# A hybrid gMLP and attention decoder step: K/V projection and context rows first, scores at the first gating chunk, layer-norm rstd by Newton steps, two y stores

**Profiler page.** One profiled execution on the slowest core, in us unless ns is written; L12 is line 12 of the kernel. 1 busy time (PEld: TensorE's weight loads), 2 busy tenths in 40 slices (PEclk: granted clock), 3 DMA queues, 4 the chain that ended last, 5 costly groups with the idle time before them and its releaser, 6 DMA issues.

```text
span 225.1 us, 6345 instructions; the slowest of 8 cores (222.6 to 225.1 us)
## 1 busy us (share of the span) xinstructions
PE 208.9 (93%) x2708; PEld 203.7 (91%) x2708; DVE 177.6 (79%) x353; ACT 146.5 (65%) x254; POOL 18.1 (8%) x34
## 2 busy tenths in 40 slices
...
GB/s 149 293 310 325 336 330 340 321 338 339 345 347 328 348 313 306 307 342 310 215 310 310 339 348 329 342 338 344 339 341 328 303 296 345 326 324 139 3 0 95
DMA packets 11596, 66.06 MB, mean 294 GB/s; under 512 B 1301, under 2 KB 2606, under 8 KB 4272
## 3 DMA queue, kind: packets, MB, share of 16 engines
...
## 4 chain that ended last, share of the span: by engine, by line
PE 53%; DVE 20%; DMA 13%; ACT 6%; SPq 3%; issue 2%; DVEq 0%; ACTq 0%
PE PS L852 15%; DMA W<-in_w_all 13%; DVE Wl L551 12%; PE PS L857 12%; PE PS L859 11%; PE PS L858 11%; ACT Wh L328 3%; DVE cc L796 3%; SPq L259 1%; ACT Pm L401 1%; PE PS L930 1%; PE PS L967 1%; PE PS L944 1%; DVE Gl L807 1%; DVE G L802 1%
## 5 line engine op out<-in xcount | busy, mean ns | idle before, releaser
L551 DVE SCALAR_TENSOR_TENSOR Wl<-W,Wh 128x2048 f16<-128x2048 f32 x39 | 88.3, 2284 | 5.9 <-ACT Wh L328 5.8
L328 ACT ACTIVATE Wh<-W 128x2048 f16<-128x2048 f32 x39 | 74.0, 1902 | 8.2 <-DMA W<-in_w_all 8.1
L852 PE MATMUL PS<-H,W 128*128 128x131 f32 (+1 forms) x608 | 71.2, 275 | 0.7 <-DMA W<-in_w_all 0.7
L852 PEld LDWEIGHTS PS<-H,W 128*128 128x128 f32 x608 | 69.4, 189 | 1.2 <-DMA W<-in_w_all 0.9
L857 PE MATMUL PS<-Hh,Wh 128*128 128x131 f16 x336 | 59.9, 223 | 1.9 <-DVE Wl L551 1.6
L859 PE MATMUL PS<-Hh,Wl 128*128 128x131 f16 x336 | 59.9, 221 | 0.0
L858 PE MATMUL PS<-Hl,Wh 128*128 128x131 f16 x336 | 59.9, 220 | 0.0
L857 PEld LDWEIGHTS PS<-Hh,Wh 128*128 128x128 f16 x336 | 32.6, 97 | 2.6 <-issue 2.4
L858 PEld LDWEIGHTS PS<-Hl,Wh 128*128 128x128 f16 x336 | 33.2, 99 | 0.1
L859 PEld LDWEIGHTS PS<-Hh,Wl 128*128 128x128 f16 x336 | 32.4, 97 | 0.0
L857 PE MATMUL PS<-Gh,Wh 128*128 128x131 f16 x176 | 31.1, 223 | 0.3 <-DVE Wl L551 0.3
...
## 6 DMA issues: line engine op xcount, KB each, us to landing
...
```

The costliest lines, as they stand in the source:

```text
L328: A(Wh[:, s % NH, :], W[:, c % NW, :], ACT.Copy, scale=W_UP).then_inc(hi_done, 1)
L551: STT(Wl[:, s % NH, :], W[:, SPLIT[s] % NW, :], W_UP, Wh[:, s % NH, :], ALU.mult, ALU.subtract)\
L852: return MM(out, W[:, c % NW, blk(i)], x, start=first, stop=last)
```

**Timings so far.**

| what | value |
|---|---|
| time, median of 3 runs | 228.41 us (227.62 to 243.88) |
| the profiled execution: its time, its span on the slowest core | 226.82 us, 225.1 us |
| spans of the 8 cores | 222.6 to 225.1 us |
| TensorE (PE) busy | 208.9 us, 93% |
| VectorE (DVE) busy | 177.6 us, 79% |
| ScalarE (ACT) busy | 146.5 us, 65% |
| PE busy in 80 to 120, 120 to 160, 160 to 200 us | 37.16, 38.95, 39.65 us |
| DVE busy in the same | 35.02, 38.88, 38.98 us |
| bytes moved | 66.06 MB, 294 GB/s over the span |

**Reference program.**

```python
h = rms_norm(x, g_mix)                       # D = 1024, one layer
z = h @ w_in                                 # columns u | v | q | k | v_att | gate_A | gate_B
u, vg = gelu(z_u), layer_norm(gelu(z_v))
y_a = u * (tril(w_s) @ vg + b_s)             # within 128-position chunks, 8 channel groups
q, k = rotary(q), rotary(k)
y_b = sink_softmax(banded(q @ k.T) / 8) @ v_att   # window 128: own block and the block before
x = x + (sigmoid(gate_A) * (y_a @ w_pa) + sigmoid(gate_B) * (y_b @ w_pb)) @ w_o
z = rms_norm(x, g_ffn) @ w_up                # 1024 -> 6144
c = causal_depthwise_conv3(z)
x = x + (gelu(c[:3072]) * c[3072:]) @ w_down
y = rms_norm(x, g_final)
```

**Change tried.** The K/V chunk becomes chunk 0 and the context rows are loaded right behind it; rope and attention rows come earlier too. K and V are computed from rows that have the gain but not yet the rstd (`H0`), and the rstd is put in afterwards, in the rope factors and in the V copy. Q follows, then V is transposed, the first gMLP v chunk runs, and the scores of prompt and sample stand behind it rather than behind u. The transposes of gelu(v) move behind the first gate chunk. Gelu of u is taken straight from PSUM. The rstd of the layer norm is made on VectorE by a bit shift and three Newton steps, where ScalarE took Ln and Exp. There are 22 warm-up products for 28. Chunk 9 is split in place of chunk 5, and both plans are new. The output y leaves in two stores from one queue, not in four from two.

```diff
-WARM_UP = 28
...
-C_Q, C_KV, C_GV, C_U, C_GB, C_GA = 0, 2, 3, 5, 7, 11
+WARM_UP = 22
...
+C_KV, C_Q, C_GV, C_U, C_GB, C_GA = 0, 1, 3, 5, 7, 11
 C_PB, C_PA, C_O, C_UP, C_DN = 15, 17, 19, 23, 47
...
-WHOLE = tuple(range(C_U)) + (6, 7, 8, 9) + (C_O,) + tuple(C_UP + j for j in UP_WHOLE) + (CHUNKS - 1,)
+WHOLE = tuple(range(C_U)) + (5, 6, 7, 8) + (C_O,) + tuple(C_UP + j for j in UP_WHOLE) + (CHUNKS - 1,)
 SPLIT = [c for c in range(CHUNKS) if c not in WHOLE]
...
-HI_PLAN = (0, 1, 0, 0, 0, 0, 0, 0, 0, 0, 0, 1, 1, 1, 0, 1, 0, 2, 1, 0, 0, 0, 0, 1, 2, 0, 1, 1, 0, 0,
-           0, 2, 0, 1, 1, 1, 0, 2, 0, 0, 1, 1, 0, 0, 1, 1, 0, 1, 0, 0, 1, 1, 1, 1, 1, 1, 0, 0, 1, 1,
-           2, 3, 0, 0, 1, 0, 0, 0)
-LO_PLAN = (1, 0, 0, 0, 0, 0, 0, 0, 3, 0, 1, 1, 0, 0, 4, 0, 0, 0, 0, 0, 1, 0, 2, 0, 0, 1, 2, 0, 1, 1,
-           1, 0, 1, 1, 0, 0, 1, 0, 1, 0, 1, 0, 1, 1, 1, 1, 1, 0, 1, 0, 1, 0, 2, 4, 0, 0, 2, 0, 0, 0)
+HI_PLAN = (0, 0, 0, 0, 0, 0, 0, 0, 3, 0, 0, 0, 0, 0, 3, 1, 0, 2, 0, 0, 1, 1, 0, 1, 0, 1, 0, 1, 1, 0,
+           1, 1, 0, 1, 1, 0, 1, 0, 1, 0, 1, 1, 1, 0, 1, 0, 0, 1, 1, 1, 0, 2, 0, 1, 0, 1, 7, 0, 0, 0,
+           0, 0, 0, 0, 0)
+LO_PLAN = (0, 0, 1, 1, 0, 0, 2, 0, 0, 2, 0, 1, 2, 0, 0, 1, 0, 1, 0, 0, 2, 0, 0, 1, 2, 0, 0, 2, 0, 1,
+           0, 1, 1, 0, 1, 0, 1, 1, 0, 0, 1, 1, 1, 0, 1, 1, 0, 1, 1, 0, 1, 4, 3, 0, 0, 0, 0, 0)
...
@@ -264,16 +265,16 @@
             .then_inc(x_in[1], 16)
         sp.dma_start(W[:, 0, 0:CH // 2], w_first[0]).then_inc(w0_in, 16)
         sp.dma_start(W[:, 0, CH // 2:CH], w_first[1]).then_inc(w_in[0], 16)
+        sp.dma_start(Xp[:, :, :], x_prev).then_inc(x_in[2], 16)
         load_w(1)
+        sp.dma_start(ropesb[:, :, :], rope).then_inc(rope_in, 16)
         load_w(2)
-        sp.dma_start(Xp[:, :, :], x_prev).then_inc(x_in[2], 16)
         load_w(3)
-        sp.dma_start(ropesb[:, :, :], rope).then_inc(rope_in, 16)
+        sp.dma_start(attsb[:, :], att_rows).then_inc(att_in, 16)
+        sp.dma_start(attE[:, :], att_ex).then_inc(attE_in, 16)
         load_w(4)
         sp.dma_start(lnrow[:, :], lnv).then_inc(lnv_in, 16)
         load_w(5)
...
-        for i in (0, 2):
+        for i in range(2):
             sp.wait_ge(y_rdy, i + 1)
-            sp.dma_start(y[:, 2 * i:2 * i + 2, :], X[:, 2 * i:2 * i + 2, :]).then_inc(stored, 16)
-        sp.wait_ge(stored, 16 * 12)
+            sp.dma_start(y[:, 4 * i:4 * i + 4, :], X[:, 4 * i:4 * i + 4, :]).then_inc(stored, 16)
+        sp.wait_ge(stored, 16 * 10)
...
             A(sq1[:, 4 * i:4 * i + 4, 0:T], X[:, 4 * i:4 * i + 4, :], ACT.Square).then_inc(sq_done, 1)
         act.wait_ge(eps_set, 1)
-        norm_root(1, slice(0, T), 7)
-        act.wait_ge(h_rdy, 1)
-        A(Hh[:, :, :], H[:, :, :], ACT.Copy, scale=X_UP).then_inc(h_hi, 1)
         act.wait_ge(x_in[2], 16)
         A(sq1[:, :, T:TK], Xp[:, :, :], ACT.Square).then_inc(sq_done, 1)
+        norm_root(1, slice(0, T), 7)
...
+        norm_root(2, slice(T, TK), 6)
+        act.wait_ge(w_used, C_KV + 1)
+        swap(lambda r: Ksw[r, :], lambda r: PS[r, 2, 0:TK]).then_inc(k_swap, 1)
+        act.wait_ge(h_rdy, 1)
+        A(Hh[:, :, :], H[:, :, :], ACT.Copy, scale=X_UP).then_inc(h_hi, 1)
         act.wait_ge(w_used, C_Q + 2)
         swap(lambda r: Qsw[r, :, :],
              lambda r: PH[r, 0:2, :, 0:T].rearrange("p b h c -> p (b h) c")).then_inc(q_swap, 1)
-        norm_root(2, slice(T, TK), 6)
         hi()
-        act.wait_ge(w_used, C_KV + 1)
-        swap(lambda r: Ksw[r, :], lambda r: PS[r, 2, 0:TK]).then_inc(k_swap, 1)
-        A(Vt[:, 0:T], PS[:, 3, 0:T], ACT.Copy).then_inc(v_ev, 1)
         hi()
-        nc.scalar.preload_act_table_set(GELU_TANH)
-        hi()
-        act.wait_ge(w_used, C_GV + 2)
-        A(gvT[:, :, :], PH[:, 4:6, :, 0:T].rearrange("p b h c -> p (b h) c"), ACT.Gelu_apprx_tanh).then_inc(gv_rdy, 1)
...
         def softmax(g):
...
+
         softmax(0)
-        act.wait_ge(nmr_rdy, 1)
-        for i, (n, bank, v) in enumerate(((P, 0, vn), (EX, 5, vnE))):
...
         hi()
         softmax(1)
+        hi()
         act.wait_ge(nmE_done, 1)
         A(Pe[:, :], Pe[:, :], ACT.Exp, scale=SCALE, bias=stE[:, 1:2], accum_out=stE[:, 3:4])
         A(stE[:, 4:5], stE[:, 2:3], ACT.Exp).then_inc(expE_done, 1)
         nc.scalar.preload_act_table_set(GELU_TANH)
+        act.wait_ge(w_used, C_GV + 2)
+        A(gvT[:, :, :], PH[:, 4:6, :, 0:T].rearrange("p b h c -> p (b h) c"), ACT.Gelu_apprx_tanh).then_inc(gv_rdy, 1)
         hi()
 
+        def take_u(i):
+            act.wait_ge(w_used, C_U + i + 1)
+            A(U[:, 2 * i:2 * i + 2, :], PH[:, 6 + i, :, 0:T], ACT.Gelu_apprx_tanh, scale=back(C_U + i)).then_inc(u_rdy, 1)
+
...
+        take_u(0)
+        hi()
+        take_u(1)
+        hi()
         for i in range(KT):
             gate(i)
...
             hi()
-            if 1 <= i <= KVH:
-                probs(i - 1)
+            if i < KVH:
+                probs(i)
+                hi()
+            if i == 2:
+                act.wait_ge(nmr_rdy, 1)
+                for i, (n, bank, v) in enumerate(((P, 4, vn), (EX, 5, vnE))):
+                    A(v[:, :], PS[0:n, bank, :], ACT.Identity, scale=lnr[0:n, 2, i:i + 1], bias=lnr[0:n, 3, i:i + 1])\
+                        .then_inc(vraw, 1)
                 hi()
...
+        for i in range(2):
+            t = slice(4 * i, 4 * i + 4)
+            dve.wait_ge(x_in[2], 16)
+            TT(H0[:, t, T:TK], Xp[:, t, :], colsb[:, 0, t].unsqueeze(2).broadcast_to([P, 4, P]), ALU.mult).then_inc(gp_rdy, 1)
         dve.wait_ge(sq_done, 3)
         link(TT(sq1[:, 0:4, T:TK], sq1[:, 0:4, T:TK], sq1[:, 4:8, T:TK], ALU.add))
         link(TT(sq1[:, 0:2, T:TK], sq1[:, 0:2, T:TK], sq1[:, 2:4, T:TK], ALU.add))
         TT(ssum[:, T:TK], sq1[:, 0, T:TK], sq1[:, 1, T:TK], ALU.add).then_inc(ss_done, 1)
-
-
+        norm_rstd(1, slice(0, T), 7)
+        dve.wait_ge(h0_rdy, 2)
+        TT(H[:, :, :], H0[:, :, 0:T], rstd_over(KT), ALU.mult).then_inc(h_rdy, 1)
+        norm_rstd(2, slice(T, TK), 6)
         dve.wait_ge(rope_in, 16)
-        TT(ropeq[:, :, :], ropesb[:, :, 0:T], rstd_over(2), ALU.mult).then_inc(rq_rdy, 1)
-        cos, sin = (ropeq[:, i:i + 1, :].broadcast_to([P, GRP, T]) for i in range(2))
+        TT(ropesb[:, :, :], ropesb[:, :, :], rstd[:, :].unsqueeze(1).broadcast_to([P, 2, TK]), ALU.mult).then_inc(rq_rdy, 1)
+        dve.wait_ge(w_used, C_KV + 1)
+        TT(Vt[:, :], PS[:, 3, 0:TK], rstd[:, :], ALU.mult).then_inc(v_ev, 1)
         dve.wait_ge(rq_rdy, 1)
+        dve.wait_ge(k_swap, 1)
+        TT(K[:, 0:TK], PS[:, 2, 0:TK], ropesb[:, 0, :], ALU.mult).then_inc(k_cos, 1)
+        link(TT(Ksw[:, :], Ksw[:, :], ropesb[:, 1, :], ALU.mult))
+        dve.wait_ge(k_cos, 1)
+        TT(K[:, 0:TK], K[:, 0:TK], Ksw[:, :], ALU.add).then_inc(k_rdy, 1)
+        dve.wait_ge(h_hi, 1)
+        STT(Hl[:, :, :], H[:, :, :], X_UP, Hh[:, :, :], ALU.mult, ALU.subtract).then_inc(hs_rdy, 1)
+        cos, sin = (ropesb[:, i:i + 1, 0:T].broadcast_to([P, GRP, T]) for i in range(2))
         dve.wait_ge(q_swap, 1)
         TT(Q[:, :, :], PH[:, 0:2, :, 0:T].rearrange("p b h c -> p (b h) c"), cos, ALU.mult).then_inc(q_cos, 1)
         link(TT(Qsw[:, :, :], Qsw[:, :, :], sin, ALU.mult))
         dve.wait_ge(q_cos, 1)
         TT(Q[:, :, :], Q[:, :, :], Qsw[:, :, :], ALU.add).then_inc(q_rdy, 1)
-        norm_rstd(2, slice(T, TK), 6)
-        link(TT(ropesb[:, :, T:TK], ropesb[:, :, T:TK], rstd[:, T:TK].unsqueeze(1).broadcast_to([P, 2, P]), ALU.mult))
         dve.wait_ge(q_rdy, 1)
         for g in range(KVH):
             last = V.tensor_copy(Qz[rows_of[g], :, GRP * g:GRP * g + GRP],
                                  Q[rows_of[g], :, P:T].rearrange("p r e -> p e r"))
         last.then_inc(qz_rdy, 1)
...
-        dve.wait_ge(w_used, C_KV + 1)
-        dve.wait_ge(v_ev, 1)
-        TT(Vt[:, T:TK], PS[:, 3, T:TK], rstd[:, T:TK], ALU.mult).then_inc(v_prev, 1)
...
-
-        dve.wait_ge(gvt_done, 1)
-        for i, (n, bank) in enumerate(((P, 0), (EX, 5))):
-            link(V.bn_stats(bst[0:n, i, :], PS[0:n, bank, :]))
-            link(V.bn_aggr(mv[0:n, i, :], bst[0:n, i, :]))
-        TS(lnr[:, 0, :], mv[:, :, 1], EPS, None, ALU.add).then_inc(lnv_done, 1)
+        dve.wait_ge(vt_done, 1)
+        V.tensor_copy(V2[:, :, :].rearrange("p a c -> p (a c)"), PS[:, 6, 0:2 * P])
+        V.tensor_copy(VE[:, :], PS[0:EX, 6, 2 * P:3 * P]).then_inc(v_rdy, 1)
         lo()
         dve.wait_ge(attE_in, 16)
         link(TS(snk[:, 0, :], snk[:, 0, :], -1.0, None, ALU.mult))
         link(TS(snE[:, 0:1], snE[:, 0:1], -1.0, None, ALU.mult))
         dve.wait_ge(s_done, 1)
+        dve.wait_ge(se_done, 1)
+        TT(Pe[:, :], PS[0:ER, 7, 0:T + P], bandE[:, :], ALU.add).then_inc(maskedE, 1)
...
-        dve.wait_ge(lnv_done, 1)
-        dve.wait_ge(lns_done, 1)
-        link(newton(lnr[:, 0, :], lnr[:, 1, :], lnr[:, 2, :], lnr[:, 2, :]))
-        STT(lnr[:, 3, :], mv[:, :, 0], -1.0, lnr[:, 2, :], ALU.mult, ALU.mult).then_inc(nmr_rdy, 1)
-        lo()
-        for g in range(KVH):
```

(211 more changed lines are left out.)

20 lines of the change are left out of this document (3 added, 17 removed).

**Estimate beforehand.** TensorE was taken to bound the kernel from about 10 us on; 2 us of gains less 1.8 of losses, with perhaps 1 us from fewer waits, gave about 1 us faster, 227.3 us; 234 us at worst, over 2% faster unlikely.

**Outcome.** The kernel now needs 2.3% more time.

The change makes the kernel slower: it took 232.55 and 233.23 us where the kernel before took 227.16 to 228.41 us, and the ratio is 1.0227 (95% interval 1.0151 to 1.0302). Either kernel also had executions of 244 to 252 us, in which the cores of a die show a lower granted clock; every comparison here leaves those out. The profiled execution took 232.55 us with a span of 230.8 us on its slowest core, where the kernel before had 226.82 and 225.1 us. The granted clock is given as a share of TensorE's full speed of 2.4 GHz. So the loss to be explained is 3 us at least.

What follows compares the result with a forecast made beforehand.

Steps and rivals of the forecast that it cites:

- six warm-up products fewer: At the kernel's start: fewer warm-up products let real work begin earlier, limited by the first half chunk's landing; gain 0.7 us.
- a wait for weights: Before chunk 1: context rows ahead of it give the K/V chunk twice the work, so the 0.69 us gap goes.
- a wait for chunk 5's low half: At chunk 5: it is no longer split, so TensorE's wait for its low half goes; gain 0.57 us.
- a chain of 6.2 us: Between the head groups: copy, high half, low half and normalising against 4.7 us of TensorE work; new gap some 1.5 us.
- The Newton steps: In the layer norm's rstd: they replace two table functions off the path; no time counted.
- 0.7 us at the scores: Ahead of the scores: Q is rotated next to its use, which may cost 0.3 us more.
- later waits: In the later plan: fewer waits would save perhaps another 1 us.
- The prediction's worst case: Gates and up-projection: low halves held back on a nearly full VectorE; three waits of one split (2.3 us) make 234 us.
- Two stores for four: At the end: scaling of y takes 1.46 us either way, last store leaves at about the same time; nothing gained.

**Why the prediction was wrong.**

**The main cause.** Forecast were about 1 us less, 227.3 us; the change took 1.014 and 1.023 times as long as the kernel before. The new plans put the low half of chunk 9 on VectorE ahead of work that TensorE needs at 50 us. VectorE stands idle for 11.2 us in front of it, then has 4.6 us of low halves, the second softmax normalising and the whole layer norm to do at once. TensorE stands still for 2.23, 1.45 and 1.27 us on the slowest core, and the granted clock then falls to 0.50 (1.2 GHz), at an estimated cost of 1.7 us there. With the order of all other work kept, but chunk 6 split in place of chunk 9, the next high and low halves spread over other entries, and the first low half done in VectorE's idle time, the kernel took 224.49 us for 229.72 us: the standstill and the clock behind it cost 5.2 us, and the change without them is 1.8 us faster than the kernel before (226.31 us). That run moved the split and the plan entries together, so how much of the 5.2 us each would give alone stays open.

**Two suspects that are out.** The plan of the late stages isn't the cause: set back to that of before, alone, it left gaps of 2.7 and 1.2 us in the gating stage, and set back in a kernel with chunk 5 split it made 229.3 and 229.9 us into 230.5 and 231.2 us. Nor is the loading of the weights the main cause: with the gaps closed, the same stream of weights kept TensorE full from 50 to 70 us.

**The gains came, in part by luck.** The prediction counted 0.7 us for six warm-up products fewer, 0.69 us for a wait for weights and 0.57 us for a wait for chunk 5's low half, about 2 us. On the slowest cores TensorE's first real product started at 8.28 us for 9.76 us, 1.5 us earlier, and both waits are gone. The net of everything but the standstill, 1.8 us, is near the 2 us, but no run sets its terms apart, and two of them the sum didn't have: a new wait of 0.86 us for the context rows (none to 1.26 us on other cores), and a faster end, told below.

**The loss had the right mechanism and the wrong size: this step failed.** The prediction saw that VectorE would do a low half between the two head groups, and weighed a chain of 6.2 us (copy, high half, low half, normalising) against 4.7 us of TensorE's own work: one gap of 1.5 us. Three terms were missing or small:

- The chain measured 6.8 us (ScalarE's copy of the first group's probabilities 1.02, high half 1.91, low half 2.29, normalising 1.55 us) against 4.5 us of TensorE's own work; the gap was 2.23 us.
- The chain was followed to its first reader alone. Behind the second head group, VectorE had another low half (2.28 us) and the layer norm, from 56.03 to 60.43 us, and behind them the scaling of v. The mixing products waited 1.45 us for that, and the next gate 1.27 us for the low half behind it. The Newton steps, which replace two table functions, were called off the path; with shift and seed they are eleven small operations, some 0.2 us each, from 58.10 to 60.24 us in the middle of this late chain, and together longer than the 1.45 us wait behind them. With chunk 6 split the same steps ran from 50.01 to 52.14 us and the mixing products waited for nothing.
- The sum has no term for the clock, which the kernel before holds at 1.00 up to its last products. In the change it fell to 0.50 behind one of the gaps on every core, for an estimated 1.3 to 2.9 us in two profiled executions, 1.7 us on the slowest core of either.

With the 0.7 us at the scores (0.3 predicted) the losses were 4.95 + 1.7 + 0.7 = 7.4 us where 1.8 stood in the sum. Part was given back: from 80 to 120 us TensorE was busy for 37.16 us before and 39.14 us after, a hint that some 2 us of later waits went, though other work lies in that window and no run shows it. The prediction's worst case, late halves in the gates, named the right kind of event, and the sum left it out.

**Order and clock.** VectorE stood for 11.22 us in front of one low half, while the exponentials that the normalising behind it needs were done at 38.2 us. The Trainium skill's page "PSUM — Partial Sum Buffer", under "Engine vs sequencer instructions", calls the queues of ScalarE, VectorE and GpSimd strict first in, first out. The trace agrees. On the slowest core the granted clock was 1.00 up to the third gap and 0.50 behind it. The page "TensorE: Matmul & The Clock Gate" of the Trainium skill, under "HAM oscillation — how this bites in real kernels", says that waits between bursts can put the array back to its low clock, so that the next work starts cold. The trace agrees in kind, with waits shorter than those of the kernel that the page describes.

**The end: a second, smaller miss.** Two stores for four, from one queue, were forecast at nothing, since the last store would leave at about the same time. The scaling took 1.32 us for 1.46 us, but from its start to the end of the span the kernel before took 5.71 us on its slowest core and 4.2 to 5.7 us on all eight, the changed one 3.95 us and 3.9 to 4.1 us: about 1 us won on the mean core, in one profiled execution of each. No run set the number of stores apart from the number of queues.
